# Gate and up products of the experts in three fp32r parts, and the sample rows of w_in in column groups

## What was changed

Gate and up are now split like down: 44 "entries" of gate and up (four 128 x 128 blocks each) and 22 of down go through one ring of 11 high parts. ACT writes the high part, DVE the low part in place, POOL every fourth low part of the gates. The gathered tokens are split too (`hgH`, `hgL`). The rest products of a pass stand in one row behind the gates, ahead of the wide down products. In `w_in`, seven of nine blocks of each layer compute the 32 sample tokens with unsplit fp32 weights in four column groups, ahead of the split of that block; DVE sums the four groups. The fp32 input of those tokens is kept in `hS`.

```diff
-                                for k in range(KD):
-                                    last = mm(ps[:, 2 * w + f % 2, 0:CAP], wslot[b % MSLOT][:, k * width + c0:k * width + c0 + P],
-                                              hg[:, k, :], start=(k == 0), stop=(k == KD - 1))
-                                last.then_inc(done, 1)
+                                for half in range(2):
+                                    e = 4 * f + 2 * w + half
+                                    split, count = lows_done(n, e)
+                                    pe.wait_ge(split, count)
+                                    wh, wl = entry_high(e), entry_part(wslotR, final, e)
+                                    for i in range(4):
+                                        k = 4 * half + i
+                                        for j, (a, h) in enumerate(((wh, hgH), (wl, hgH), (wh, hgL))):
+                                            last = mm(ps[:, 2 * w + f % 2, 0:CAP], a[:, i, :], h[:, k, :],
+                                                      start=(k == j == 0), stop=(k == KD - 1 and j == 2))
+                                    last.then_inc(e_used, 1)
                         if not final:
                             gather(n + 1)
-                        for u, (k, c) in enumerate(down_units(final)):
-                            if c == 0 and k + AHEAD < FB:
-                                rest_product(k + AHEAD)
-                            pe.wait_ge(dn_split, n * DUNITS + u + 1)
+                        for k in range(FB):
+                            rest_product(k)
+                        for u in range(DUNITS):
+                            k, c = down_unit(final, u)
+                            e = GENT + u
+                            pe.wait_ge(e_low, lows_done(n, e)[1])
...
+                    def entry_split(n, e, final):
+
+                        b = entry_block(final, e)
+                        act.wait_ge(moe_full[b % MSLOT], moe_landed(n, b))
+                        A(entry_high(e), entry_part(wslot, final, e), ACT.Copy).then_inc(e_high, 1)
...
+                    def entry_low(n, e, final):
+
+                        dve.wait_ge(e_high, n * ENT + e + 1)
+                        if e >= GENT:
+                            dve.wait_ge(rest_done, n * FB + down_unit(final, e - GENT)[0] + 1)
+                        V.tensor_tensor(entry_part(wslotR, final, e), entry_part(wslot, final, e), entry_high(e).bitcast(FP),
+                                        ALU.subtract).then_inc(e_low, 1)
...
+                def sample_rows(n):
...
+                    for half in range(2):
+                        for g in range(4):
+                            k = 4 * half + g
+                            last = mm(ps[32 * g:32 * g + 32, SAMPLE, 0:ZB], hS[:, k, :], raw[:, k * ZB:(k + 1) * ZB],
+                                      start=(half == 0), stop=(half == 1))
+                        last.then_inc(zs_half, 1)
```

More of the change, by code:

```diff
@@ L55 @@
 DCOL = 512
-DUNITS = 2 * FB
-NHIGH, AHEAD = 8, 3
+GENT, DUNITS = 4 * FB, 2 * FB
+ENT = GENT + DUNITS
+NHIGH = 11
 AW = 512
@@ L78 @@
 ZITER, ZBODY = 3, 3
+ZTILED = 2
 GITER, GBODY = 3, 4
@@ L258, in encoder_step @@
         csil = sb("csil", [P, KD, 32])
+        hS = sb("hS", [P, KD, DEC])
         mod = sb("mod", [P, 48, 2])
@@ L313, in encoder_step @@
         sgy = sb("sgy", [P, 2, CAP], over="z_third")
+        place["z_fourth"] = (place["sgy"][0] + place["sgy"][1], DCOL * 4)
+        assert sum(place["z_fourth"]) <= sum(place["z"])
         ytok = sb("ytok", [P, TILES, D], over="z")
         wide = sb("wide", [P, 3, D], over="xT")
+        place["xT_second"] = (place["wide"][0] + place["wide"][1], place["xT"][1] - place["wide"][1])
+        hgL = sb("hgL", [P, KD, CAP], FR, over="xT_second")
         xg = sb("xg", [CH, 2, D], over="oT")
@@ L328, in over_gates @@
             return t
-        hg = over_gates("hg", [P, KD, CAP])
+        hgH = over_gates("hgH", [P, KD, CAP], FR)
         hidH = over_gates("hidH", [P, FB, MAIN], FR)
@@ L338, in encoder_step @@
         ppS = sb("ppS", [P, SLOT], FR, over="pp")
-        highR = sb("highR", [P, NHIGH, DCOL], FR, over="hT")
+        place["oT_fourth"] = (place["ysr"][0] + place["ysr"][1], 2 * DCOL * 4)
+        assert sum(place["oT_fourth"]) <= sum(place["oT"])
+        high8 = sb("high8", [P, 8, DCOL], FR, over="hT")
+        high2 = sb("high2", [P, 2, DCOL], FR, over="oT_fourth")
+        high1 = sb("high1", [P, DCOL], FR, over="z_fourth")
+        highs = [high8[:, i, :] for i in range(8)] + [high2[:, i, :] for i in range(2)] + [high1[:, :]]
         wslot = [slots[:, i, :] for i in range(NSLOT)] + [w_more[:, i, :] for i in range(4)] \
@@ L430, in encoder_step @@
         xgt_ready, hg_ready = sem("xgt_ready"), sem("hg_ready")
-        g_done, u_done, rest_done = sem("g_done"), sem("u_done"), sem("rest_done")
+        rest_done, hgl_ready = sem("rest_done"), sem("hgl_ready")
         e_silu, e_hid, hd_ready = sem("e_silu"), sem("e_hid"), sem("hd_ready")
-        dn_high, dn_split, dn_used = sem("dn_high"), sem("dn_split"), sem("dn_used")
+        e_high, e_low, e_lowP, e_used = sem("e_high"), sem("e_low"), sem("e_lowP"), sem("e_used")
         ysb_ready, ysr_ready = sem("ysb_ready"), sem("ysr_ready")
@@ L456, in encoder_step @@
         z_ready, z_evac = sem("z_ready"), sem("z_evac")
+        zs_half, zs_copied, zs_done = sem("zs_half"), sem("zs_copied"), sem("zs_done")
         past_loaded = sem("past_loaded")
@@ L479, in encoder_step, with z_tiles @@
         act_chain, dve_chain = sem("act_chain"), sem("dve_chain")
-        NZ = ZITER * ZBODY * TILES
+        NB = ZITER * ZBODY
+        NZS = NB - ZTILED
+        def z_tiles(n):
+            return SAMPLE * n + min(n, ZTILED)
+        NZ = z_tiles(NB)
         NATT = TILES * 2 * AH
@@ L556, in moe_freed, with down_unit, gate_entry, entry_block @@
             if b >= GU:
[L557 to L564, removed]
+                return e_used, n * ENT + GENT + min(4 * (b - GU) + 4, DUNITS)
+            return e_used, n * ENT + 4 * min(b - b % 2 + 1, FB - 1) + 2 * (b % 2) + 2
+        def down_unit(final, u):
+            return (u % FB, u // FB) if final else (u // 2, u % 2)
         def down_slot(k):
             return (GU + k // 2) % MSLOT, (k % 2) * D
+        def gate_entry(e):
+            f, w, half = e // 4, e // 2 % 2, e % 2
+            width = 2 * P if f < FB - 1 else P
+            return f - f % 2 + w, half * 4 * width + f % 2 * P, width
+        def entry_block(final, e):
+            return gate_entry(e)[0] if e < GENT else GU + down_unit(final, e - GENT)[0] // 2
+        def entry_part(slots_of, final, e):
+            if e >= GENT:
+                k, c = down_unit(final, e - GENT)
+                slot, at = down_slot(k)
+                return slots_of[slot][:, at + c * DCOL:at + (c + 1) * DCOL].rearrange("p (k n) -> p k n", n=P)
+            b, at, width = gate_entry(e)
+            k0 = at // (4 * width) * 4
+            return slots_of[b % MSLOT][:, 0:KD * width].rearrange("p (k n) -> p k n", k=KD)[:, k0:k0 + 4, at % width:at % width + P]
+        def entry_high(e):
+            return highs[e % NHIGH].rearrange("p (k n) -> p k n", n=P)
+        def by_pool(e):
+            return NHIGH <= e < GENT and e % 4 == 3
+        POOL_LOWS = [e for e in range(ENT) if by_pool(e)]
+        VECTOR_LOWS = [e for e in range(ENT) if not by_pool(e)]
+        def lows_done(n, e):
+            if by_pool(e):
+                return e_lowP, n * len(POOL_LOWS) + POOL_LOWS.index(e) + 1
+            return e_low, n * len(VECTOR_LOWS) + VECTOR_LOWS.index(e) + 1
         def vector_rows(L):
@@ L761, in low @@
                         pool.wait_ge(pw_high, proj_halves(name, it, j) + half)
+                        if name[0] == "z" and it * ZBODY + j >= ZTILED:
+                            pool.wait_ge(zs_half, 2 * (NZS * L + it * ZBODY + j - ZTILED) + half + 1)
                         G.tensor_tensor(low_part[:, c], raw[:, c], high[:, c].bitcast(FP), ALU.subtract).then_inc(pw_split, 1)
@@ L776, in _ @@
                 pool.wait_ge(z_evac, NZ * (L + 1))
+                pool.wait_ge(zs_done, NZS * (L + 1))
                 for pre, zz, nt in (("p", z[:, 0:SAMPLE, :], SEQ), ("s", z[0:DEC, SAMPLE:TILES, :], DEC)):
@@ L830, in _, with pool_lows @@
             before = pool.value_load(etab[0:1, MAX_PASS + 1:MAX_PASS + 2], min_val=NEXP - 1, max_val=MAX_PASS - 2)
+            def pool_lows(n):
+                for e in POOL_LOWS:
+                    pool.wait_ge(e_high, n * ENT + e + 1)
+                    G.tensor_tensor(entry_part(wslotR, False, e), entry_part(wslot, False, e), entry_high(e).bitcast(FP), ALU.subtract)\
+                        .then_inc(e_lowP, 1)
+            with pool.Fori(0, before) as it:
+                pool_lows(it)
+            pool_lows(before)
             pool.wait_ge(scratch_written, before * 80 + 16)
@@ L988, in indexer_columns @@
```

(154 more changed lines are left out.)

4 lines of the change are left out of this document (1 added, 3 removed).

## The program it belongs to

```python
z = jnp.einsum('btd,dn->btn', h, lw['w_in'])
...
def swiglu(h, wg, wu, wd):
    return (jax.nn.silu(h @ wg) * (h @ wu)) @ wd
...
    for e in range(N_EXPERTS):
        out = out + gate[:, e:e + 1].astype(tok.dtype) * swiglu(tok, wg[e], wu[e], wd[e])
```

## The kernel as it stood

| what | value |
|---|---|
| median of 3 runs | 2244.67 us (2242.77 to 2249.7) |
| the profiled execution | 2240.91 us, span 2239.1 us, mean granted clock 0.969 |
| PE busy | 2156.4 us (96%) |
| PEld, DVE, ACT, POOL busy | 1936.8, 927.8, 653.1, 265.5 us |
| chain that ended last: gate and up (L1376), w_in (L998), down (L1389), rest (L1358) | 17%, 11%, 6%, 2% of the span |
| stretch 1850 to 2180 us (expert passes) | PE busy 330.00 us of 330.00, DMA share 0.83, 265 GB/s, granted clock 1.00 |

### Profiler output for the unedited kernel

How to read it: one execution, slowest core, us unless ns; L and a number is a source line. 1 busy time by engine, 2 the same in 40 slices (tenths; PEclk the granted TensorE clock), 3 DMA queues, 4 the chain that set the end, 5 groups by cost and what they waited for, 6 DMA issues and landing times.

```text
span 2239.1 us, 39143 instructions
## 1 busy us (share of the span) xinstructions
PE 2156.4 (96%) x15943; PEld 1936.8 (87%) x15945; DVE 927.8 (41%) x2077; ACT 653.1 (29%) x1236; POOL 265.5 (12%) x176
## 2 busy tenths in 40 slices
PE   5999999999999999999999999999999999999995
PEld 4888999778989999999888997868898889888993
DVE  4032942545543333334226905635413332333347
ACT  4223322331232122224234322321413321233223
POOL 1233342000000000002224431000010000000002
PEclk8999999979999999999999999979999999999998
DMA  8664231602242243223644220002578878887883
GB/s 305 224 240 139 88 94 38 193 1 70 76 120 82 71 115 90 63 77 119 206 131 135 78 92 15 1 31 71 188 251 260 267 244 259 263 270 247 257 291 101
DMA packets 276649, 328.28 MB, mean 147 GB/s; under 512 B 7807, under 2 KB 232717, under 8 KB 275965
## 3 DMA queue, kind: packets, MB, share of 16 engines
q1 hardware_dynamic: 268224, 303.41, 42.8%
q0 software_dynamic: 5632, 18.41, 2.5%
q10 hardware_dynamic: 2668, 4.71, 0.6%
HBM read 310.29 MB, written 26.16 MB: 150 GB/s over the span
## 4 chain that ended last, share of the span: by engine, by line
PE 92%; DVE 3%; DMA 2%; ACT 2%; issue 1%; ACTq 0%; POOL 0%; DVEq 0%; SPq 0%; POOLq 0%
PE ps L1404 17%; PE ps L1376 17%; PE ps L1050 16%; PE ps L998 11%; PE ps L1389 6%; PE ps L924 5%; PE ps L1211 3%; PE ps L1197 3%; PE ps L1358 2%; PE ps L944 2%; PE ps L1175 2%; PE ps L1339 1%; PE ps L1432 1%; DVE oT L1987 1%; PE ps L893 0%
## 5 line engine op out<-in xcount | busy, mean ns | idle before, releaser
L1050 PE MATMUL ps<-hH,slotsR 128*128 128x272 f32 x1536 | 292.3, 289 | 2.1 <-ACT oT L1606 2.1
L1404 PE MATMUL ps<-hR,wR 128*128 128x272 f32 x2016 | 253.0, 288 | 1.8 <-DVE wR L2139 1.8
L1404 PEld LDWEIGHTS ps<-hR,wR 128*128 128x128 f32 x2016 | 252.7, 188 | 2.0 <-issue 2.0
L1050 PEld LDWEIGHTS ps<-hH,slotsR 128*128 128x128 f32 x1536 | 244.6, 190 | 2.7 <-issue 2.7
L1050 PE MATMUL ps<-hL,slotsR 128*128 128x272 f32 x768 | 224.1, 292 | 0.0
L1376 PE MATMUL ps<-hg,slots 128*128 128x160 f32 x1536 | 214.8, 300 | 0.6 <-ACT hg L1702 0.6
L1376 PEld LDWEIGHTS ps<-hg,slots 128*128 128x128 f32 x1536 | 210.5, 190 | 4.7 <-issue 4.1
L998 PE MATMUL ps<-slotsR,hH 128*128 128x250 f32 (+1 forms) x720 | 201.9, 280 | 0.0
L998 PE MATMUL ps<-wz,hH 128*128 128x250 f32 (+1 forms) x680 | 195.1, 287 | 4.5 <-DVE hL L1846 4.5
L998 PE MATMUL ps<-wz,hL 128*128 128x250 f32 (+1 forms) x680 | 190.1, 280 | 0.0
L2139 DVE TENSOR_TENSOR wR<-slots,wR 128x1024 fp32r<-128x1024 f32 (+1 forms) x76 | 82.4, 1085 | 247.4 <-ACT wR L1501 247.4
(11 more groups left out here) (385 smaller groups left out, 3552.6 us busy)
## 6 DMA issues: line engine op xcount, KB each, us to landing
w_more<-in_moe_w_down SPq DMA_DIRECT2D x32, 1024.0 KB, 5.3
slots<-in_w_in SPq DMA_DIRECT2D x24, 1024.0 KB, 5.2
slots<-in_moe_w_up SPq DMA_DIRECT2D x24, 1024.0 KB, 5.6
slots<-in_ada_w SPq DMA_DIRECT2D x19, 1024.0 KB, 7.2
slots<-in_w_in SPq DMA_DIRECT2D x18, 1000.0 KB, 5.1
slots<-in_moe_w_gate SPq DMA_DIRECT2D x16, 1024.0 KB, 5.8
w_more<-in_moe_w_gate SPq DMA_DIRECT2D x16, 1024.0 KB, 5.5
w_more<-in_moe_w_up SPq DMA_DIRECT2D x16, 1024.0 KB, 5.7
```

The lines of the kernel that those rows point to most:

```text
L1050: last = mm(ps[:, 2 * out_pair + a, 0:HALF], w[:, c], r[:, n], start=(k == i == 0), stop=(k == KD - 1 and i == 2))
L1404: last = mm(ps[:, 2 * out_pair + h, 0:HALF], wR[:, buf, a, k * P:(k + 1) * P], rhs(k, b)[:, c], start=(first and k == 0 and i == 0), stop= ...
```

## Timing with the edit

The edit cost 3.3% of the run time.

| what | before | after |
|---|---|---|
| median of all runs | 2243.72 us (2239.07 to 2249.7, 4 runs) | 2346.09 us (2312.27 to 2368.52, 4 runs) |
| ratio after / before | | 1.0329, 95% interval 1.0275 to 1.0383 |
| profiled execution, span, granted clock | 2239.1 us, 0.969 | 2310.3 us, 0.963 |
| DVE, ACT, POOL busy | 927.8, 653.1, 265.5 us | 1137.7, 875.8, 363.6 us |
| instructions | 39143 | 44128 |

Two of the four runs after (2367.04 and 2368.52 us) ran at a lower mean granted clock (0.94), and the ratio leaves them out, so it stands for about 2243.7 x 1.0329 = 2318 us, 74 us more.

The account below looks back on a forecast made before the run. TensorE was taken as the limit in both changed places, busy without a gap from 1640 to 2180 us. The terms +62 - 23 - 12 = +27 us, plus some waits at the seams, gave 2277 us, range 2225 to 2312 us.

Parts of the forecast that it names:

- Gate and up, +62 us forecast: Gate and up: a product goes from 280 ns to 324 ns, three weight loads of 108 ns; times 1408, +62 us.
- The rival, 75 ns a record and 2140 us,: Gate and up: fp32r weight loads overlap better, 75 ns; gates fall 77 us, kernel ends near 2140 us; faster 0.24.
- The sample rows of w_in, -23 us forecast: 32-token row of w_in, 14 blocks: 24 records (2.8 us) become 16 in four column groups (1.15 us); minus 23 us.
- The small down sets in one row, -12 us forecast: Small down sets in one row save two switches, 0.2 us each: about 1.6 us a pass, minus 12 us in all.
- DVE needs about 3.3 us per gate step ... so the splitting should hide: Gate steps: DVE's splits of 0.69 us need about 3.3 us against 5.2 us of TensorE, so splitting should hide.
- some waits at the seams: Waits at the seams, given no size of their own, added to the +27 us sum to reach 2277 us.

## Looking back

### Why the prediction was right about the direction and short on the size

The forecast was 2277 us, slower; the kernel got 3.3% slower, about 74 us instead of 33 us. The main cause is that TensorE's weight loads set the pace of gate and up: three fp32r products of 160 columns cost 335 ns where one fp32 product cost 272 ns, which makes 87 us over the eight passes. A stop in the last pass adds 24 us; the small down sets in one row and the sample rows of w_in give back some 20 us each. Two steps of the prediction failed: the size of the gates' term, and the reckoning that the splitting hides behind TensorE in every pass.

- **Gate and up, +62 us forecast, 87 us measured.** The step was that each of the three records must load its own 128 x 128 weights, and that one load follows the other. That was right. The distance was 111.5 ns; with only 64 weight columns and the same 160 moving columns it fell to 74 ns, and with 96 moving columns and the same 128 weight columns it stayed at 111 ns at full clock. Both prices were off. After: 108 ns a record came from the slope of load lengths (189 ns for 128 columns, 108 for 32), and 111.5 ns were measured, which is 15 us over 1408 products. Before: 280 ns a product came from busy time over count, and neighbouring records lie 136 ns apart, 272 ns a product, which is another 11 us. The better price of a load stood in the trace of the kernel before: the four fp32 records of 64 columns that the prediction averaged to 98 ns begin 59, 111, 112 and 112 ns ahead of the record behind each. The Trainium skill, page "TensorE: Matmul & The Clock Gate", section "LDWEIGHTS (loading the stationary operand)", gives a load time in ns as columns divided by 1.2, which makes an estimate of about 107 ns for 128 columns. The trace comes near it at full clock, with 111.5 ns between records, and not at half clock, with 213 ns.
- **The rival, 75 ns a record and 2140 us,** did not come. Such a distance shows up at the first record of a pass, 70 ns behind a wide down product, and throughout an entry (four weight blocks) when the weight columns are halved (74 ns): the moving columns were not the limit.
- **The sample rows of w_in, -23 us forecast.** With that part alone the kernel ran at 0.9928 of the kernel before, some 16 us faster, and w_in ended 19.8 us earlier. Right, a little large.
- **The small down sets in one row, -12 us forecast, -20 us measured.** The step counted the saved switches, 0.2 us each. It left out that a set itself gets shorter in the row, 0.44 us against 0.57 us. Small sets and wide down products took 22.77 us a pass before and 20.26 us after.
- **"DVE needs about 3.3 us per gate step ... so the splitting should hide", and "some waits at the seams".** This is the step whose mechanism failed. It held in seven of eight passes, 80.4 us each. In the last, DVE's queue also holds sums of gathered rows, and the change had moved the start of the gathers: POOL's nine low parts stood ahead of them. DVE waited 17.40 us, TensorE 9.76 us, and then TensorE ran at 1.2 GHz, so the pass took 103.0 us. With the gathers put ahead of seven of the nine low parts, and nothing else changed, the stop was gone, the clock stayed at full speed through the last pass, the experts took 23.9 us less, and the ratio to the kernel before fell from 1.0329 to 1.022: 2297.75 us, which lies inside the forecast range of 2225 to 2312 us. So the stop carried the kernel out of the range. The prediction costed the work of each engine and never read what stands behind what in POOL's queue. The Trainium skill, the same page, section "Architectural detail: the array is 16× 32×32, not 1× 128×128", calls the queues of ScalarE and VectorE strictly first in, first out, and GpSimd's so for each of its cores. The trace agrees for VectorE: it stood 17.40 us at its wait for the gathered rows, and low parts whose high parts were ready by 2224.6 us began only behind it, at 2233.3 us.

By the profiles the sum is +87 for the gates, -20 for the small sets in a row, +24 for the last pass, -21 up to the start of the experts and +1 behind them: +71 us, the difference of the two spans. That the misses partly cancelled was luck: the gates came out 25 us worse than forecast and the small sets 8 us better.

### What to carry to other kernels

A split of an fp32 product into three fp32r ones is to be costed by the longer of stream and weight load. Here a record of 512 moving columns took 0.23 us, while records of 160 and of 96 took 111 ns alike: where the distance does not follow the moving columns, the loads set it, and three records cost three loads. Read the distance from the starts of neighbouring records, for the old form as well as for the new one; busy time over count gave 140 ns where the records lay 136 ns apart, and over 2816 records that is 11 us. When work is given to an engine that was nearly idle, read what already stands in its queue and who waits for that, above all in the last turn of a loop, where the order differs. A stop of TensorE can cost more than its own length: here one of 9.76 us cost 24 us, because a stretch at the slow clock followed it.

### What was not expected of the hardware

- With 96 moving columns on 128 weight columns the granted clock fell from 1.00 to 0.50 about 2 us into the gates, although TensorE's records followed each other without a gap, and it stayed at 0.50 over whole windows of gates (236 records in 50 us); the kernel took 2711.61 us in one run, longer than with 160 columns. With 160 columns on the same weights it stayed at 1.00 in the first seven passes, and in all eight where the stop was removed. Why the clock falls in the one and not in the other was not tested.
- The distance that the weight loads set follows the clock: 111 ns a record at 2.4 GHz, 213 ns at 1.2 GHz.
- A stop of 9.76 us was followed by more than 20 us at half clock, with gate records of 160 columns back to back; the clock rose again only at 2264.4 us, in the row of small sets behind the gates.
